# Two-block fp32 network on one core: order of weight splits, evictions and waits in the second block's layers

**Trace summary.** How to read it: one execution, slowest core, us unless ns; L and a number is a source line. 1 busy time by engine, 2 the same in 40 slices (tenths; PEclk the granted TensorE clock), 3 DMA queues, 4 the chain that set the end, 5 groups by cost and what they waited for, 6 DMA issues and landing times. The chain is left out here.

```text
span 3713.9 us, 56085 instructions
## 1 busy us (share of the span) xinstructions
PE 3605.0 (97%) x23128; PEld 3253.6 (88%) x23128; DVE 2438.0 (66%) x3618; ACT 1736.8 (47%) x2283; POOL 278.5 (7%) x316
## 2 busy tenths in 40 slices
PE   6998999999999999999999999999999999999998
PEld 6977989899998988898888888889899888888887
DVE  8766666566566655657766767666556577576676
ACT  4335344344444444445545535443544555454453
POOL 6640000000000210001000000022000100000000
PEclk9988999999999999999999999999999999999999
DMA  4221444555545454344555555544434355545554
GB/s 175 92 81 69 159 185 174 200 183 180 192 181 187 149 185 146 127 160 147 183 191 182 185 189 186 186 152 175 172 137 142 142 182 183 191 182 184 190 182 150
DMA packets 90942, 616.44 MB, mean 166 GB/s; under 512 B 10048, under 2 KB 12864, under 8 KB 33344
## 3 DMA queue, kind: packets, MB, share of 16 engines
q1 hardware_dynamic: 90688, 612.85, 45.7%
HBM read 610.72 MB, written 2.10 MB: 165 GB/s over the span
## 5 line engine op out<-in xcount | busy, mean ns | idle before, releaser
L2347 DVE TENSOR_TENSOR wlo<-raw,whi 128x2048 fp32r<-128x2048 f32 (+3 forms) x421 | 922.9, 2192 | 289.8 <-ACT whi L2167 286.5
L1883 PE MATMUL gemm<-x_pair,whi 128*128 128x512 f32 x2816 | 1006.3, 402 | 8.6 <-DVE x_pair L2510 5.1
L2167 ACT CAST whi<-raw 128x2048 fp32r<-128x2048 f32 (+3 forms) x422 | 767.3, 1820 | 272.8 <-DMA raw<-in_stream_dram 272.8
L1884 PE MATMUL gemm<-x_pair,wlo 128*128 128x256 f32 x2816 | 792.4, 281 | 0.0
L1883 PEld LDWEIGHTS gemm<-x_pair,whi 128*128 128x128 f32 x2816 | 531.0, 189 | 141.5 <-issue 5.4
L1884 PEld LDWEIGHTS gemm<-x_pair,wlo 128*128 128x128 f32 x2816 | 533.7, 190 | 1.0
L1883 PE MATMUL gemm<-f_pair,whi 128*128 128x512 f32 x1408 | 497.7, 399 | 0.0
L1884 PE MATMUL gemm<-f_pair,wlo 128*128 128x256 f32 x1408 | 395.4, 281 | 0.0
L1567 DVE TENSOR_TENSOR wlo<-raw,whi 128x2048 fp32r<-128x2048 f32 (+2 forms) x149 | 330.2, 2216 | 83.2 <-ACT whi L1499 82.8
L1499 ACT CAST whi<-raw 128x2048 fp32r<-128x2048 f32 (+2 forms) x150 | 276.2, 1843 | 99.0 <-DMA raw<-in_stream_dram 99.0
L1883 PEld LDWEIGHTS gemm<-f_pair,whi 128*128 128x128 f32 x1408 | 264.5, 188 | 66.1
(11 more groups left out here) (526 smaller groups left out, 7147.7 us busy)
## 6 DMA issues: line engine op xcount, KB each, us to landing
raw<-in_stream_dram SPq DMA_DIRECT2D x446, 1024.0 KB, 4.8
raw<-in_stream_dram SPq DMA_DIRECT2D x96, 896.0 KB, 4.5
raw<-in_stream_dram SPq DMA_DIRECT2D x32, 768.0 KB, 4.1
raw<-in_stream_dram SPq DMA_DIRECT2D x16, 960.0 KB, 4.6
raw<-in_stream_dram SPq DMA_DIRECT2D x4, 952.0 KB, 4.6
xT<-in_hT_dram SPq DMA_DIRECT2D x4, 544.0 KB, 10.0
xT<-in_hT_dram SPq DMA_DIRECT2D x1, 2176.0 KB, 8.9
out_dram<-xT SPq DMA_DIRECT2D x3, 512.0 KB, 2.9
```

The source lines that it names most:

```text
L1883: pe.matmul(both, whi[:, slot(n), k * P:k * P + P], pairs[:, :, c, :], start=(k == 0), stop=False, skip_group_check=True)
L1884: return pe.matmul(bank(use)[:, 0:T2], wlo[:, slot(n), k * P:k * P + P], pairs[:, 0, c, :], start=False, stop=(k == nk - 1), skip_group_ch ...
L2167: act.copy(whi[:, slot(n), 0:wide], raw[:, slot(n), 0:wide]).then_inc(w_hi, 1)
L2347: dve.tensor_tensor(wlo[:, slot(n), 0:wide], raw[:, slot(n), 0:wide], whi[:, slot(n), 0:wide].bitcast(F32), ALU.subtract).then_inc(w_lo, 1)
```

**Timings so far.**

- time, median of 3 runs (lowest to highest): 3700.54 us (3695.14 to 3704.64)
- the profiled execution, its span: 3715.72 us, 3713.9 us
- busy: PE, DVE, ACT, POOL: 3605.0 (97%), 2438.0 (66%), 1736.8 (47%), 278.5 (7%) us
- granted TensorE clock, mean of the span: 0.981
- granted clock and PE busy, 1360 to 1412 us (cmp tiles and just after, layer 0): 0.90, 47.04 of 52 us
- granted clock, 1373.1 to 1378.7 us (inside the cmp tiles): 0.71
- a full weight tile, issue to landing (1024 KB, median): 4.8 us
- high part and low part of a full tile (mean): 1.82 us (ACT), 2.19 us (DVE)

**Task.**

```python
# one layer of the second block, cut to its core (f32 throughout)
z = rms_norm(x, g_mix_pre) @ w_in                  # tiles a, at, d, dv, c, cv, b, bv
kc = gelu(blocks_of_k @ cmp_k1) @ cmp_k2           # tiles cmp (4 for k, 4 for v), then cmp2
o = concat(nsa(...), stick_breaking(...), forgetting(...), differential(...))   # 16 chunks of 128 rows
x = x + rms_norm(o @ w_out, g_mix_post)            # tiles w1 (12 chunks of o), then w2 (the other 4)
u = causal_conv3(rms_norm(x, g_mlp_pre) @ w_up)    # tiles up: gate and value in turn
x = x + rms_norm((gelu(u_gate) * u_val) @ w_down, g_mlp_post)   # tiles dn
```

**Change tried.** Four reorderings in the layers, with no arithmetic changed. (1) The first w1 tile waits for the four `d` heads (chunks 12 to 15) one by one, each before the chunk that needs it, instead of for all four before its first matmul. (2) At the first three w2 tiles VectorE makes the low part of tile n + 2 after two of the four evictions instead of before them. (3) The high part of the fifth up tile is made ahead of the first up tile's copy on ScalarE (before: at the third up tile), its low part at the start of the second up tile's work on VectorE (before: in the middle of the third's). (4) At the cmp tiles ScalarE puts off the end piece of attention (copies and exp) until it has made the next tile's high part.

```diff
--- before.py
+++ after.py
@@ -2092,8 +2092,9 @@
                             pe.wait_ge(bank_free, u0 + use - 3)
                             if k == 0:
                                 pe.wait_ge(taken, groups)
-                                pe.wait_ge(d_low, 4)
                             for j, c in enumerate(W1_CHUNKS):
+                                if k == 0 and c >= 12:
+                                    pe.wait_ge(d_low, c - 11)
                                 pe.matmul(bank(use)[:, 0:T2], wh(j * P, P), fh2[:, c, :], start=(j == 0), stop=False)
                                 pe.matmul(bank(use)[:, 0:T2], wh(j * P, P), fl2[:, c, :], start=False, stop=False)
                                 m = pe.matmul(bank(use)[:, 0:T2], wl(j * P, P), fh2[:, c, :], start=False, stop=(j == 11))
@@ -2307,13 +2308,18 @@
                         act.wait_ge(hid_done, j + 1)
                         act.activation(fh2[:, j - up_at[pass_of(j)], :], hid[:, j % 2, :], ACT.Copy).then_inc(f_high, 1)
 
+                    held = None
                     for n, (kind, k, wide, mid, end) in enumerate(PLAN2):
                         if n in FIRST2:
                             join(FIRST2.index(n))
                             if kind == "up":
                                 act.activation(unused[:, :], eps[:, :], ACT.Gelu_apprx_tanh)
-                        if n not in FIRST2 and n - 1 not in FIRST2:
+                                hi(n + 4)
+                        if n not in FIRST2 and n - 1 not in FIRST2 and n != FIRST2[1] + 2:
                             hi(n + 2)
+                        if held is not None:
+                            side(held)
+                            held = None
                         if kind == "up":
                             up(n, k)
                         if kind == "dn":
@@ -2335,7 +2341,10 @@
                             a = k // 4
                             act.wait_ge(w_used, n0 + n + 1)
                             act.activation(hidg[:, a, :], bank(USE2["cmp", k])[0:CMPW, 0:256], ACT.Gelu_apprx_tanh).then_inc(hidden, 1)
-                        side(end)
+                        if kind == "cmp":
+                            held = end
+                        else:
+                            side(end)
 
                 @ph.block.vector
                 def _(dve):
@@ -2550,6 +2559,8 @@
                         u = whole[:, k % 2, :]
                         dst = (cg, cv)[odd][:, j % 2, :]
                         col = j + F2 * odd
+                        if k == 1:
+                            lo(n + 3)
                         dve.wait_ge(u_copied, k + 1)
                         dve.tensor_tensor(u, bank(use)[:, 0:T2], u, ALU.add).then_inc(bank_free, 1)
                         dve.wait_ge(bank_free, u0 + use + 1)
@@ -2558,7 +2569,7 @@
                         dve.tensor_tensor(u, u, rstd_x[:, :], ALU.mult).then_inc(u_scaled, 1)
                         if not odd and j not in up_at:
                             low_f(j - 1)
-                        if n not in FIRST2 and n - 1 not in FIRST2:
+                        if k > 2:
                             lo(n + 2)
                         dve.wait_ge(ident, k + 1)
                         dve.scalar_tensor_tensor(out=dst[:, 1:T2], in0=u[:, 0:T2 - 1], scalar=gain("conv1", col), in1=dst[:, 1:T2],
@@ -2650,7 +2661,8 @@
                             up(n, k)
                             continue
                         late = kind == "dn" and k >= len(PASSES2) * DC - 2
-                        if n not in FIRST2 and n - 1 not in FIRST2 and not late:
+                        inside = kind == "w2" and k < 3
+                        if n not in FIRST2 and n - 1 not in FIRST2 and not late and not inside:
                             lo(n + 2)
                         if kind == "dn":
                             down(n, k)
@@ -2672,6 +2684,8 @@
                                 c = 4 * k + e
                                 dve.wait_ge(part_done, c + 1)
                                 dve.tensor_tensor(y2[:, c, :], y2[:, c, :], bank(USE2[kind, k] + e)[:, 0:T2], ALU.add).then_inc(bank_free, 1)
+                                if inside and e == 1:
+                                    lo(n + 2)
                         else:
                             evac(n, kind, k)
                         if (kind, k) == ("c", 0):
```

**Estimate beforehand.** TensorE was taken to bound the kernel, so only its waits and low-clock stretches in the two layers could be won. The terms -13 - 8 - 3 + 8 = -16 us gave 3684 us, range 3669 to 3697.

**Effect.** New time over old: 0.9911, so faster.

The change takes 3674.99 us in the median (3668.13 to 3681.85, six executions), the kernel before 3703.99 us beside it (3695.14 to 3716.78, six executions): a ratio of 0.9911, 95% interval 0.9891 to 0.9931. That is 29 us faster. The profiled execution of the change took 3668.45 us (span 3666.7 us) against 3715.72 us before, so the two profiles lie further apart, 47 us, than the medians.

What follows compares the result with a forecast made beforehand.

Steps and rivals of the forecast that it cites:

- The cmp term: At the cmp tiles: exp behind the high part removes TensorE's 10.1 us of probs waits and a low-clock stretch, gaining 13 us.
- The rival of the forecast: Cmp tiles gain nothing as VectorE paces them, up stall costs 6 us a layer: +1 us, 3702 us; no own chance.
- The w1 term: At the first w1 tile: the 5.4 us wait goes, and 1.4 us a layer of low clock behind it: 8 us gained.
- The w2 term: At w2: the first eviction no longer stands behind a low part of 2.2 us: 3 us gained.
- The up term: At the up tiles: the fifth's wait goes, but TensorE stands 4 to 5 us at the sixth: net 8 us lost.

**Why the prediction was right, and which terms were off.**

**The main cause.** The kernel is faster because ScalarE's exp no longer stands between VectorE's mask and the next high part at the cmp tiles. The stages around them shift by 9.1 us in each layer, 18.2 us in all, where the four parts together bring 25 us net; with that part alone undone the kernel took 3693.7 us instead of 3675.0. Before, low part, mask, exp and high part followed one another in a ring of about 5.1 us a tile. Behind the change the low parts start 3.7 us apart, ScalarE waits for loads instead of for the mask, and TensorE is busy for all of the 52 us that were 47.04 busy before (layer 0). The Trainium skill (TensorE: Matmul & The Clock Gate, section "Architectural detail: the array is 16× 32×32, not 1× 128×128") says that ScalarE and VectorE take their instructions strictly in order; the trace of before agrees: ScalarE sat idle 2.53 us ahead of an exp that waited for the mask while the next tile's cast, 1.89 us, stood behind it.

**The cmp term (exp behind the high part; forecast 13 us, measured 18.2).** The mechanism was right, the size was not. The sum took TensorE's waits for probs, 10.1 us, and the low clock of one stretch, 1373 to 1379 us. The clock was low a second time, at 0.72 from 1393 to 1405 us, behind a further wait for probs. In the kernel before:

```profile
1373.10:1378.70 5.60, 3.80 (x19) 3.74 (x20) 3.72 (x11) 2.56 (x4) 0.00 (x0) 0.71 0.13 42
...
1393.00:1405.00 12.00, 11.14 (x61) 9.75 (x61) 7.95 (x23) 6.11 (x11) 0.00 (x0) 0.72 0.48 175
```

Layer 0 then adds up, by an estimate from these rows: 4.9 us of waits, 1.1 us for 3.80 busy us at 0.71 (the sum's 1.6 us took the whole 5.60, waits included), and 3.1 us for 11.14 busy us at 0.72 make the 9.1 us measured. The second stretch was left out as if it would stay; it ran at 1.00 once the waits were gone. A wait's cost had to be read as the wait and all of the low clock behind it, but that clock is not sure to fall: with exp put back in its old place, a wait of 0.96 us at the same point had a clock of 1.00 behind it, where 0.86 us had been followed by 0.72. The rival of the forecast, that VectorE with its copies later would pace the cmp tiles, did not come true: TensorE waits for nothing there in layer 0.

**The w1 term (the first w1 tile no longer waits for all late heads; forecast 8 us, measured 8.7).** Right: TensorE starts the first w1 tile without a wait, and the granted clock there is 1.00 instead of 0.76.

**The w2 term (the first evictions go ahead of a low part; forecast 3 us, measured 4.0).** Right in kind: the wait for the squares falls from 3.1 to 0.9 us. Another 1.7 us came at the join behind it, where the granted clock over 13 us was 0.87 instead of 0.74 in layer 0; that was not forecast. Neither this part nor the one at w1 was tried alone; in the kernel before with the early split alone both waits stood (5.4 and 3.0 us).

**The up term (the early split of the fifth up tile; forecast 8 us lost, measured 7.8).** Right in mechanism and size: the cast waits for the load, the first up tile's copy on ScalarE stands behind it, the chain of up tiles starts late, and TensorE stands 4.4 us at the sixth tile where 4 to 5 were forecast, with the clock at 0.81 over those 9 us. Not all of it is the split's: without this part the same stretches still took 2.6 us more than before in the two layers together, as the clock fell to 0.76 over 7 us behind the fifth tile's wait, which had left it at 1.00 before. The split itself costs 5 us by the paired starts; the lowest execution without it is 8.2 us under that of the change (3659.9 against 3668.1). So this part of the change is a loss.

**The total (forecast 16 us faster, measured 29).** The time, 3675.0 us, lies inside the range of 3669 to 3697. By the paired starts the four parts bring 25 us, so 9 of the 13 us by which the forecast fell short are in its terms, 5 of them at the cmp tiles. The other 4 us between the medians are of the size of the rhythm's changes: TensorE's matmul pairs at the up and dn tiles run for hundreds of us in one of two rhythms, 12 us a layer apart, which were no part of the sum. How much of it a median holds is luck: over 29 other executions the kernel before had a median of 3715.9 us, 41 us above the change, while the lowest execution of before (3691.5 us) lies 23 us above the lowest of the change (3668.1 us). The profile before had the wider rhythm in both layers and the profile after the closer one in nearly all of both, which is 24 of the 47 us between the two profiles.

Which rhythm comes is not settled by the early split. Behind its pause layer 0 of the change went from the wider to the closer one; with the split put alone into the kernel before, the same pause turned layer 0 from close to wide and left layer 1 wide; and without the split the rest of the change had the closer one in both layers from the fifth up tile on. A single added pause of 4.6 us turned one layer from close to wide and the other from wide to close. That a pause shifts the odds is a hint of the times and not shown: 23 of 35 executions of the kernel before took 3711 to 3722 us, around its profile with both layers wide (3715.7 us); an execution of the change with both layers wide would, by an estimate from 12 us a layer, take about 3693 us, and none of its six executions took more than 3682 us.

**What to carry to other kernels.**

Where two engines hand work to each other tile by tile, look for a ring: if the time between starts of one step equals the sum of the steps on both engines, move the step that nobody needs soon behind the one that the next tile needs. Before a preparation is moved up, ask when its buffer's load lands: ahead of that it holds up everything behind it on its engine, as the early cast did here, which waited 1.55 us for its load and in the end made TensorE wait 4.4 us for a later tile. And pair the instructions of two traces one by one before stretches are compared: half of the difference between these two profiles lay in a matmul rhythm that also differs between executions of one and the same kernel.

**What was unexpected of the hardware.**

- A long row of matmul pairs (512 and 256 columns, each with its own weights) has two steady rhythms at a granted clock of 1.00: three pairs in 1040 or in 1060 ns, by the paired starts. The first matmul of a pair shows as 391 to 395 ns against 395 to 403 ns. Behind the last pause of a layer a rhythm lasts for some 620 to 660 us, 12 us of a layer's time. It changed at pauses with a clock dip, in both directions, and once at a wait of 1.97 us with the clock at 1.00. What sets which one follows isn't known from these runs.
- In the kernel before, a wait of 1.76 us at the fifth up tile left the clock at 1.00; in the kernel without the early split waits of 2.0 and 1.8 us at the same tile had a dip behind them (0.76 over 7 us in layer 0, 0.77 over 5 us in layer 1). The length of the wait does not decide it: in the kernel before with the added pause, waits of 2.0 us at that tile left the clock at 1.00 in both layers.
- The 512-column matmuls of these pairs, each with its own weights, start 230 to 233 ns (closer rhythm) or 232 to 241 ns (wider) ahead of the next one. The Trainium skill (TensorE: Matmul & The Clock Gate, section "Wait — 56ns, not 53.3ns?") states 215.7 ns for back-to-back matmuls of 512 columns at the full clock; the traces show more for these pairs, and the measurement decides.
